# Two output norms of a decoder block, emitted alternately instead of one after the other

### What is the reference?

```python
def rmsnorm(x, g):
    xf = x.astype(jnp.float32)
    return xf * lax.rsqrt(jnp.mean(xf * xf, axis=-1, keepdims=True) + EPS) * g

# mixer_block, h = rmsnorm(x)
    o_r, s_ret_new = retention_chunked(rq, rk, rv, s_ret.astype(f32))    # 4 heads of 256
    mu = jnp.mean(o_r, axis=-1, keepdims=True)
    var = jnp.mean(jnp.square(o_r - mu), axis=-1, keepdims=True)
    o_r = ((o_r - mu) * lax.rsqrt(var + EPS)).reshape(b, t, RET_V) * ret_gn_g
    y_a = (jax.nn.silu(rg) * o_r) @ w_branch_a
    ...
    o_g, s_gdn_new = gated_delta_chunked(gq, gk, gv, beta, g, s_gdn.astype(f32))  # 8 heads of 128
    o_g = rmsnorm(o_g, gdn_norm_g) * jax.nn.silu(z.reshape(b, t, GDN_HEADS, GDN_DV))
    y_b = o_g.reshape(b, t, GDN_V) @ w_branch_b
    merged = jax.nn.sigmoid(ga) * y_a + jax.nn.sigmoid(gb) * y_b
    return merged @ w_out, s_ret_new, s_gdn_new, conv_new
```

### What was edited?

Both norms become generators that yield before each operation, and `_drive` takes one operation from each in turn, the RMSNorm first. The arithmetic and the shapes stay as they are. To allow the order, the GroupNorm's scratch GNS moves from OG to the upper part of QKVB, and its bf16 copy of OR from MRG to the lower part, under the name FA (with the writes to GQ, GK and GV for the copy). Each engine then sees this order:

- ACT: Square of OG; Copy of OR; Square of OR; Ln of half 0; Copy of the means; Exp of half 0; Ln of GroupNorm; Ln of half 1; Exp of GroupNorm; Exp of half 1
- DVE: scale of half 0; square of the means; gain of half 0; variance; gate of half 0; add of EPS; scale of half 1; OR minus mean; gain of half 1; OR times rstd; gate of half 1; OR times gain; ORg
- PE: sums of RMSNorm; sums of GroupNorm; branch projections

```diff
-                S.op("act", lambda e: e.activation(out=MRG[:, :], in_=OG[:, :], func=AF.Square), reads=["OG"], writes=["MRG"])
...
-                GNS, gns_r = (GNSs, "GNSs") if is_sample else (OG, "OG")
-                S.op("act", lambda e: e.activation(out=MRG[:, :], in_=OR[:, :], func=AF.Copy), reads=[or_res], writes=["MRG"])
...
+                def _g_rms():
+                    yield
+                    S.op("act", lambda e: e.activation(out=MRG[:, :], in_=OG[:, :], func=AF.Square), reads=["OG"], writes=["MRG"])
...
+                    yield
+                    S.op("pe", mm_rn, reads=["MRG", "ones_b"], writes=rbr)
+                    T4r = 4 * TBv
+                    for hf in range(2):
+                        rs_, rr_ = RNS[hf]
+                        yield
...
+                        yield
+                        S.op("act", lambda e, rs_=rs_: e.activation(out=rs_, in_=rs_, func=AF.Ln), reads=[rr_], writes=[rr_])
+                        yield
+                        S.op("act", lambda e, rs_=rs_: e.activation(out=rs_, in_=rs_, func=AF.Exp, scale=-0.5), reads=[rr_], writes=[rr_])
...
+                def _g_gn():
+                    T4 = 4 * TBv
+                    if is_sample:
+                        GNS, gns_r = GNSs, "GNSs"
+                    else:
+                        GNS, gns_r = QKVB[:, 8 * TBv:24 * TBv].bitcast(F32), "FA"
+                    OBF = FA[:, 0:8 * TBv]
+                    yield
+                    S.op("act", lambda e: e.activation(out=OBF, in_=OR[:, :], func=AF.Copy), reads=[or_res], writes=["FA"] + FA_AL)
+                    yield
+                    S.op("act", lambda e: e.activation(out=hnT[:, :], in_=OR[:, :], func=AF.Square), reads=[or_res], writes=["hnT"])
...
+                    yield
+                    S.op("pe", mm_gn, reads=["FA", "hnT", "onesq_b"], writes=[f"pb{b}" for b in gb_])
...
+                _drive([_g_rms(), _g_gn()])
```

More of the change, by code:

```diff
@@ L1330, in do_block @@
                          reads=["SR"], dma="srp")
-                T4 = 4 * TBv
-                GNS, gns_r = (GNSs, "GNSs") if is_sample else (OG, "OG")
-                S.op("act", lambda e: e.activation(out=MRG[:, :], in_=OR[:, :], func=AF.Copy), reads=[or_res], writes=["MRG"])
[L1334 to L1372, removed]
@@ L1373, in do_block, with mm_rn @@
-                S.op("dve", lambda e: e.tensor_tensor(out=ORg[:, :], in0=OR[:, :], in1=RG[:, :], op=ALU.mult), reads=[or_res, "RG"], writes=["ORg"])
+                def _g_rms():
+                    yield
+                    S.op("act", lambda e: e.activation(out=MRG[:, :], in_=OG[:, :], func=AF.Square), reads=["OG"], writes=["MRG"])
+                    while S.bank_i % 4 != 0:
+                        S.bank()
+                    rb_ = [S.bank() for _ in range(4)]
+                    assert rb_[3] == rb_[0] + 3
+                    def mm_rn(e):
+                        ins = None
+                        for h in range(GH):
+                            ins = e.matmul(PS[:, rb_[0] * 512 + h * TBv: rb_[0] * 512 + (h + 1) * TBv], lhsT=ones_b[:], rhs=MRG[:, h * TBv:(h + 1) * TBv],
+                                           start=True, stop=True)
+                        return ins
+                    rbr = [f"pb{b}" for b in rb_]
+                    yield
[4 more added lines that the diff above has]
+                        yield
+                        S.op("dve", lambda e, hf=hf, rs_=rs_: e.tensor_scalar(out=rs_, in0=PS[:, rb_[0] * 512 + hf * T4r: rb_[0] * 512 + (hf + 1) * T4r],
+                                                                             scalar1=1.0 / GDV, scalar2=EPS, op0=ALU.mult, op1=ALU.add), reads=rbr, writes=[rr_])
+                        yield
[3 more added lines that the diff above has]
+                        yield
+                        S.op("dve", lambda e, hf=hf, rs_=rs_: e.scalar_tensor_tensor(out=rs_, in0=OG[:, hf * T4r:(hf + 1) * T4r], scalar=ggdn_c[:, 0:1], in1=rs_,
+                                                                                    op0=ALU.mult, op1=ALU.mult), reads=["OG", rr_, "ggdn_c"], writes=[rr_])
+                        yield
+                        S.op("dve", lambda e, hf=hf, rs_=rs_: e.tensor_tensor(out=OGg[:, hf * T4r:(hf + 1) * T4r], in0=rs_, in1=Z[:, hf * T4r:(hf + 1) * T4r], op=ALU.mult),
+                             reads=[rr_, "Z"], writes=["OGg"])
+                    yield
@@ new lines, in _g_gn, with mm_gn @@
+                def _g_gn():
[5 more added lines that the diff above has]
+                    OBF = FA[:, 0:8 * TBv]
+                    yield
+                    S.op("act", lambda e: e.activation(out=OBF, in_=OR[:, :], func=AF.Copy), reads=[or_res], writes=["FA"] + FA_AL)
+                    yield
+                    S.op("act", lambda e: e.activation(out=hnT[:, :], in_=OR[:, :], func=AF.Square), reads=[or_res], writes=["hnT"])
+                    while S.bank_i % 4 != 0:
+                        S.bank()
+                    gb_ = [S.bank() for _ in range(4)]
+                    assert gb_[3] == gb_[0] + 3
+                    def mm_gn(e):
+                        ins = None
+                        for h in range(RH):
+                            om = PS[:, gb_[0] * 512 + h * TBv: gb_[0] * 512 + (h + 1) * TBv]
+                            oq = PS[:, gb_[0] * 512 + T4 + h * TBv: gb_[0] * 512 + T4 + (h + 1) * TBv]
+                            for c in range(2):
+                                ch = h * 2 + c
+                                e.matmul(om, lhsT=onesq_b[:], rhs=OBF[:, ch * TBv:(ch + 1) * TBv], start=(c == 0), stop=(c == 1))
+                            for c in range(2):
+                                ch = h * 2 + c
+                                ins = e.matmul(oq, lhsT=onesq_b[:], rhs=hnT[:, ch * TBv:(ch + 1) * TBv], start=(c == 0), stop=(c == 1))
+                        return ins
+                    yield
+                    S.op("pe", mm_gn, reads=["FA", "hnT", "onesq_b"], writes=[f"pb{b}" for b in gb_])
+                    pmean = PS[:, gb_[0] * 512: gb_[0] * 512 + T4]
+                    pmsq = PS[:, gb_[0] * 512 + T4: gb_[0] * 512 + 2 * T4]
+                    gbr = [f"pb{b}" for b in gb_]
+                    yield
+                    S.op("act", lambda e: e.activation(out=GNS[:, 0:T4], in_=pmean, func=AF.Copy), reads=gbr, writes=[gns_r])
+                    yield
+                    S.op("dve", lambda e: e.tensor_tensor(out=GNS[:, T4:2 * T4], in0=GNS[:, 0:T4], in1=GNS[:, 0:T4], op=ALU.mult), reads=[gns_r], writes=[gns_r])
+                    yield
+                    S.op("dve", lambda e: e.scalar_tensor_tensor(out=GNS[:, T4:2 * T4], in0=GNS[:, T4:2 * T4], scalar=-1.0, in1=pmsq, op0=ALU.mult, op1=ALU.add),
+                         reads=[gns_r] + gbr, writes=[gns_r])
+                    yield
+                    S.op("dve", lambda e: e.tensor_scalar(out=GNS[:, T4:2 * T4], in0=GNS[:, T4:2 * T4], scalar1=EPS, scalar2=None, op0=ALU.add), reads=[gns_r], writes=[gns_r])
+                    yield
+                    S.op("act", lambda e: e.activation(out=GNS[:, T4:2 * T4], in_=GNS[:, T4:2 * T4], func=AF.Ln), reads=[gns_r], writes=[gns_r])
+                    yield
+                    S.op("act", lambda e: e.activation(out=GNS[:, T4:2 * T4], in_=GNS[:, T4:2 * T4], func=AF.Exp, scale=-0.5), reads=[gns_r], writes=[gns_r])
+                    or4 = OR[:, :].rearrange("p (h c t) -> p h c t", c=2, t=TBv)
+                    yield
+                    S.op("dve", lambda e: e.tensor_tensor(out=or4, in0=or4,
+                                                          in1=GNS[:, 0:T4].rearrange("p (h t) -> p h t", t=TBv).unsqueeze(2).to_broadcast([128, RH, 2, TBv]), op=ALU.subtract),
+                         reads=[or_res, gns_r], writes=[or_res])
+                    yield
+                    S.op("dve", lambda e: e.tensor_tensor(out=or4, in0=or4,
+                                                          in1=GNS[:, T4:2 * T4].rearrange("p (h t) -> p h t", t=TBv).unsqueeze(2).to_broadcast([128, RH, 2, TBv]), op=ALU.mult),
+                         reads=[or_res, gns_r], writes=[or_res])
+                    or3 = OR[:, :].rearrange("p (c t) -> p c t", t=TBv)
+                    yield
+                    S.op("dve", lambda e: e.tensor_tensor(out=or3, in0=or3, in1=ggn_c[:, 0:8].unsqueeze(2).to_broadcast([128, 8, TBv]), op=ALU.mult),
+                         reads=[or_res, "ggn_c"], writes=[or_res])
+                    yield
+                    S.op("dve", lambda e: e.tensor_tensor(out=ORg[:, :], in0=OR[:, :], in1=RG[:, :], op=ALU.mult), reads=[or_res, "RG"], writes=["ORg"])
+                    yield
```

### What does the profiler show before the change?

How to read it: one execution, slowest core, us unless ns; L and a number is a source line. 1 busy time by engine, 2 the same in 40 slices (tenths; PEclk the granted TensorE clock), 3 DMA queues, 4 the chain that set the end, 5 groups by cost and what they waited for, 6 DMA issues and landing times. The chain is left out here.

```text
span 4629.6 us, 60535 instructions; the slowest of 8 cores (4591.2 to 4630.0 us)
## 1 busy us (share of the span) xinstructions
PE 2553.5 (55%) x19382; PEld 1921.4 (42%) x19382; DVE 2034.8 (44%) x3496; ACT 1365.0 (29%) x2930; POOL 702.7 (15%) x1018
## 2 busy tenths in 40 slices
PE   2554455546754765467447645774576456256543
PEld 1333334335543654355335434553354335135412
DVE  0237312564356345635552555356424652244352
ACT  0243101541353135323422442153215321111121
POOL 1112111111111111111111111112011201100121
PEclk8667678767876877688768777887788668555565
DMA  6992799204620551155124503540257125534466
GB/s 96 194 176 28 140 201 221 82 28 138 201 65 31 176 173 51 62 168 169 32 96 160 162 14 111 172 149 28 90 188 127 28 87 182 176 98 127 150 210 218
DMA packets 320388, 579.31 MB, mean 125 GB/s; under 512 B 47200, under 2 KB 202352, under 8 KB 320048
## 3 DMA queue, kind: packets, MB, share of 16 engines
q0 software_dynamic: 205408, 427.09, 34.6%
q1 hardware_dynamic: 114672, 148.36, 10.6%
HBM read 547.26 MB, written 79.89 MB: 135 GB/s over the span
## 5 line engine op out<-in xcount | busy, mean ns | idle before, releaser
L328 POOL DMA_DIRECT2D wslot<-scr x732 | 386.4, 530 | 2598.7 <-PE PS L1393 904.3
L372 PE MATMUL PS<-hnT_p,wslot 128*128 128x256 bf16 x4608 | 677.3, 312 | 103.8 <-DMA wslot<-w_in 51.8
L372 PEld LDWEIGHTS PS<-hnT_p,wslot 128*128 128x128 bf16 x4608 | 500.5, 111 | 231.5 <-issue 118.4
L920 DVE SCALAR_TENSOR_TENSOR CACC_p<-CIN_p,cw,CACC_p 128x256 f32<-128x256 f32 x576 | 278.8, 484 | 61.9 <-DVE CACC_p L920 1.4
L1482 PE MATMUL PS<-hnT_p,wslot 128*128 128x256 bf16 x1408 | 206.8, 296 | 70.8 <-DMA wslot<-w_up 48.0
L1147 POOL TENSOR_TENSOR MO_p<-N0T_p,moff 128x512 bf16<-128x512 bf16 x96 | 120.7, 1263 | 710.4 <-ACT N0T_p L1134 710.4
L1488 DVE TENSOR_TENSOR QKVB_p<-tmpA_p,PS 128x256 bf16<-128x256 f32 x176 | 74.1, 421 | 347.6 <-ACT tmpA_p L1487 347.6
L1164 PE MATMUL PS<-WA_p,WB_p 128*128 128x128 bf16 (+1 forms) x512 | 129.0, 302 | 169.2 <-DVE WB_p L1144 92.7
L1408 DVE TENSOR_TENSOR XOR_p<-XOR_p,PS 128x256 f32<-128x256 f32 x192 | 80.8, 421 | 288.7 <-PE PS L1505 188.8
L356 PE MATMUL PS<-ident_b,xn 128*128 128x128 bf16 (+1 forms) x424 | 49.1, 288 | 286.9 <-DVE xn L349 286.9
L1505 PE MATMUL PS<-wslot,QKVB_p 128*128 128x256 bf16 x1408 | 183.0, 298 | 40.8 <-DMA wslot<-w_down 20.3
(11 more groups left out here) (380 smaller groups left out, 5593.0 us busy)
## 6 DMA issues: line engine op xcount, KB each, us to landing
wslot<-scr POOLq DMA_DIRECT2D x692, 512.0 KB, 4.8
scr<-wslot SPq DMA_DIRECT2D x94, 512.0 KB, 7.9
wslot<-w_in POOLq DMA_DIRECT2D x36, 512.0 KB, 21.3
ARENA_s<-cmk SPq DMA_DIRECT2D x16, 1024.0 KB, 4.9
ARENA_s<-cmv SPq DMA_DIRECT2D x16, 1024.0 KB, 5.0
wslot<-scr POOLq DMA_DIRECT2D x32, 384.0 KB, 5.5
XOR_p<-xp SPq DMA_DIRECT2D x8, 1024.0 KB, 6.5
yp<-XOR_p SPq DMA_DIRECT2D x8, 1024.0 KB, 4.5
```

Source lines behind the costliest of these rows:

```text
L328: S.op("pool", lambda e: e.dma_start(out=t[:, 0:nk * ncols], in_=sc), reads=[sres], writes=[f"wslot{s}"], dma=f"wslot{s}")
L372: ins = e.matmul(pbank(b, ntok), lhsT=wv(t, k, ncols, j * 128, 128), rhs=srcT[:, k * src_cols: k * src_cols + ntok], start=(k == 0), stop= ...
L920: S.op("dve", lambda e, i=i: e.scalar_tensor_tensor(out=CACC[:], in0=CIN[:, i:i + TBv], scalar=cw[:, i * 24 + cc:i * 24 + cc + 1], in1=CAC ...
```

### How fast was the old version?

| | before |
|---|---|
| time, median of 3 runs | 4644.04 us (4642.88 to 4646.31) |
| profiled execution, its own time | 4631.96 us |
| its span, slowest core | 4629.6 us (cores 4591.2 to 4630.0) |
| busy: PE / DVE / ACT / POOL | 2553.5 / 2034.8 / 1365.0 / 702.7 us |
| the same as shares of the span | 55% / 44% / 29% / 15% |
| mean granted TensorE clock, by core | 0.731 to 0.736 |
| bytes moved, mean rate | 579.31 MB, 125 GB/s |

### Faster or slower?

The edit saved 1.3% of the run time.

The changed kernel takes 4583.9 us (median of 11 runs) against 4644.43 us (12 runs). The ratio is 0.9865, 95% interval 0.9847 to 0.9883: faster by 1.35%, 60 us by the medians and 63 us by the ratio (54 to 71). Three of the 11 runs after the change, in which one die had a mean granted clock near 0.70, and one slow run of the 12 before are in the medians, but not in the ratio.

What follows compares the result with a forecast made beforehand. The prediction took latency to bound the norm stage: 6.6 us less per block, 53 us for eight, plus 1 to 2 us for the samples' block, 54 us in sum, giving 4590 us, 8 times in 10 between 4572 and 4618.

Steps and rivals of the forecast that it cites:

- latency bounds it: Stage from Square of OG to first branch projection, 37.6 us per prompt block: engines partly idle, so it shrinks without removing work.
- One of the prediction's readings: In the norm stage DVE is busy 7.4 us of the first 15 and 11.8 of the next 20, ACT less.
- The sum: Norm stage per prompt block: GroupNorm chain starts 11.8 us earlier, less added operations, plus gaps filled: 6.6 us less.
- the RMSNorm operations that get in ahead: In DVE's queue ahead of ORg: about five operations, 6.2 us; on ACT one of 1.1 us ahead of the GroupNorm's Exp.
- some 2 us of gaps filled: Norm stage: gaps between dependent operations that another operation now fills give about 2 us back per block.
- The term of the samples' block: Norm stage of the samples' block: 1 to 2 us less, besides 53 us for the eight prompt blocks.
- nearly all would: After the norm stage: full slots and a clock recovering as before, so nearly all of 54 us reaches the end.
- a lower clock as the strongest way to the other side: Dense stages: less idle time lowers the granted clock by 3%, costing 77 us, ending near 4667 us; slower given 0.03.
- the step: From the norm stage to the kernel's end: nearly all of the 54 us saved was expected to arrive.

### Why was the prediction right?

Forecast were 4590 us, a range of 4572 to 4618, and a gain; 4583.9 us were measured, a gain of 60 us where 54 had been forecast. By the ratio the gain is 54 to 71 us, so the 6 us between forecast and result are not clear of noise.

**The main cause.** The kernel is faster because the RMSNorm of one branch and the GroupNorm of the other, two chains with no data in common, now run in each other's waits. In each of eight prompt blocks the stage from the first norm operation to the first branch projection fell from 37.62 to 30.62 us (second block; the first block's mean over the cores is 38.0 and 31.2). That is 55 to 56 us for eight. DVE's longest wait in the stage, 5.82 us before the GroupNorm's first operation on it, is the largest part. With only the buffers moved, and the old order of emission, the kernel took 1.0011 times the time before (0.9975 to 1.0047), which is no change, and that wait was still 5.73 us. So the order is the cause and the buffer moves are what allows it.

**What bounds the stage.** The prediction said that latency bounds it: no engine is busy throughout, DMA is idle with its slots full, so it can shrink without any work going away. That held: DVE was busy for 2034.8 us before and 2028.4 after, bytes moved are the same, and of the 7.0 us, 5.6 are DVE's waits for ACT (13.0 to 7.4 us); of the other 1.4, 1.1 are gaps between dependent DVE operations, six fewer of about 0.19 us. One of the prediction's readings was off without consequence: it had ACT busy for less than DVE, and in the first 15 us ACT was busy 7.5 us and DVE 7.4. The Trainium skill says in "Perfetto Trace Analysis", Roofline, that a kernel with low matmul and low HBM utilization is bound by latency, by stalls and dependencies. This stage agrees, with DMA at 0.00 and PE busy 1.87 us of the first 15 and 3.57 of the next 20.

**The sum.** The prediction took the GroupNorm chain to start 11.8 us earlier in relation to the Square of OG, and charged it with the RMSNorm operations that get in ahead, less some 2 us of gaps filled. The Copy does start 1.80 us after the Square instead of 13.60. From the Copy to the end of ORg the chain takes 28.67 us against 23.87, 4.8 us more, where 5.3 had been charged (6.2 of DVE, 1.1 of ACT, less 2). The net is 7.0 us where 6.6 had been forecast. The rows show where the difference lies (the RMSNorm works on OG in two halves, 0 and 1, with scale, gain and gate on DVE for each). Between the GroupNorm's operations on DVE stand four of the RMSNorm's, which take 1.20, 1.13, 1.19 and 1.13 us from start to next start, 4.65 in all; each breaks up a dependent pair and so saves 0.19, 0.8 in all. The fifth, the scale of half 1 (1.21 us), runs inside DVE's wait for the GroupNorm's Ln and Exp and costs nothing. ACT's Ln of half 1 delays the GroupNorm's Exp by 0.95 us (it starts 2.10 us after the GroupNorm's Ln, 1.15 before). So the five operations cost 5.9 us and not 6.2, ACT 0.95 and not 1.1, and the gaps filled, 0.8 + 1.2, give back the 2 us that were forecast.

The term of the samples' block, 1 to 2 us, came out about right, but only in its net: its stage fell by 3.2 us, from 8.6 to 5.4, while the wait of PE for weight loads in the branch projections right behind it grew from 2.3 to 5.3 us (mean of the cores). From this block's Square of OG to the end, the cores took 276.3 us on the mean before and 275.0 after. A second execution of the changed kernel had 274.5. In the prompt blocks most or all of the gain passed through: from the first block's Square of OG to the eighth's it was 3242.9 us on the mean before and 3193.6 and 3202.2 in the two executions after, 41 to 49 us less for seven times 7.0.

**Which part of the alternation matters.** The prediction did not split it. With only the GroupNorm's Copy, Square and sums emitted early, and the rest of the two norms one after the other, the kernel took 0.9903 of the time before: 5.8 of the 7 us per block. Before, these operations sat between the RMSNorm and the GroupNorm's first operation on DVE, which made DVE wait 5.82 us, although they need nothing from the RMSNorm. Taking turns over the rest of the operations gives the last 1.1 us, by putting an independent operation between two dependent ones.

The full alternation also costs something. ACT does the Ln of half 0 at 1019.00 us, but its Exp only at 1023.82, since the Copy of the means was emitted ahead of it and waits for the sums until 1022.90; DVE is idle for 5.20 us meanwhile. With the head alone emitted early, the Exp started 1.13 us after the Ln. With this Exp ahead of the Copy, the gain and the gate of half 0 could run in DVE's wait instead of between the GroupNorm's operations, where they lengthen the chain by 1.0 and 0.9 us. An estimate from these rows is thus up to 1.9 us less per block; no kernel here tried it.

**Does it reach the end?** The prediction held that nearly all would, and gave a lower clock as the strongest way to the other side. The clock of the cores stayed at 0.730 to 0.738. To test the step, time was added to and taken from the end of the same chain: with ORg written five times the stages were 77 us longer and the kernel 82 us slower (72 to 92); without two GroupNorm operations they were 35 us shorter and the kernel 27 us faster (14 to 40). Between these two, 112 us of stage made 109 us of time. With ORg written three times 39 us cost 62 (46 to 78) by the ratio, and 49 (40 to 58) over the executions in which both dies had a mean granted clock above 0.72; the 62 contain two executions with one die at 0.70 to 0.71. Why some 10 us more came out than went in isn't shown. The changed kernel run twice had PE's DMA waits at 237.0 and at 246.5 us, so scatter is likely. The three tests together bear out about one for one.

### What carries over to other kernels?

Each engine here takes its instructions in the order of emission, as the Exp shows that waited behind the Copy of the means until 1023.82 us, so that order is a schedule: two independent chains that hop between engines should be emitted head to head, and the first thing to hoist is what stands between the end of one chain and the first operation of the other on the busiest engine (here two 1.89 us ACT operations and 3.6 us of sums, worth 5.8 of 7.0 us). Scratch tiles that the two chains share are what forbids this; moving them to dead storage cost nothing that could be measured here (ratio 1.0011). Measure such a change by the length of the stage from first to last operation, not by one wait: the wait for ORg grew by 38.5 us in a kernel that won 60. And look at what follows the stage: in the samples' block a stage shorter by 3.2 us won little more than 1, since PE's wait for weight loads behind it grew by 3.0.

### What did the runs show of the hardware?

- Two DVE operations of 128 x 1024 in f32 start 1.33 to 1.39 us apart where the second needs the first and 1.13 to 1.20 us apart where it doesn't, with recorded lengths of 1.22 to 1.28 us; with 128 x 2048 it is 2.40 against 2.21. The 0.19 us per pair is the same at both sizes. The Trainium skill says in "Perfetto Trace Analysis", DVE / Act Engine Instruction, that an operation's recorded end is when its writes are acknowledged, and that the next one may begin to fetch before that; the overlapping records of independent neighbours here (start to start 1.14 us at a recorded length of 1.22) agree. In "VectorE: DVE Perf Modes", The DRAIN you can't avoid, it says of eight `tensor_copy` operations that a semaphore after each cost nothing extra; here an operation that waits for its immediate neighbour costs 0.19 us more than one that doesn't, and the measurement decides for this kernel. The lengths themselves agree with the same page, The TRN2 errata: its formula for an fp32 `tensor_tensor` add, (N + 151) / 0.96 ns, gives as an estimate 1224 ns for N = 1024 and 2291 ns for N = 2048, and the trace has 1224 and 2292.
- In the execution before, the stage of the first block took 37.7 to 38.1 us on every core, while the spans of the cores ran from 4591.2 to 4630.0 us. A change of 1 us per block is read from the stage well before the total shows it.
